# The end of a mixture-of-experts loop: the last blocks' products reordered, the last result stored in two parts, and the third gather's wait narrowed

**Profile.** The page is one execution under the profiler, slowest core; times in us unless marked ns, Lnnn a source line. Parts: engine busy times, 40 slices in busy tenths (PEclk is TensorE's granted clock), DMA queues, the critical chain, the costliest instruction groups (busy, mean ns, idle before and its releaser), DMA issues. The chain is left out here.

```text
span 1305.8 us, 19682 instructions
## 1 busy us (share of the span) xinstructions
PE 1217.2 (93%) x7464; PEld 956.7 (73%) x7464; DVE 609.9 (47%) x1092; ACT 504.3 (39%) x1072; POOL 114.4 (9%) x198
## 2 busy tenths in 40 slices
PE   6999999999989999987888999789999999989997
PEld 4878888888656655655556888569999999956776
DVE  4734673310354555488776333553334333324443
ACT  5722222221455556567665343432222222113221
POOL 2000000000000000000008000021111111003210
PEclk9999999999999999989999999799999999989999
DMA  8623444414367466442448982297887888734431
GB/s 291 207 65 100 148 131 132 133 45 155 121 217 235 159 218 185 152 169 67 140 169 224 264 274 89 87 316 250 275 281 245 260 268 272 244 84 160 161 113 48
DMA packets 101822, 233.65 MB, mean 179 GB/s; under 512 B 23161, under 2 KB 50820, under 8 KB 95599
## 3 DMA queue, kind: packets, MB, share of 16 engines
q1 hardware_dynamic: 79055, 166.50, 37.9%
q0 software_dynamic: 16160, 53.50, 14.1%
q10 hardware_dynamic: 6528, 12.58, 3.7%
HBM read 174.70 MB, written 59.81 MB: 180 GB/s over the span
## 5 line engine op out<-in xcount | busy, mean ns | idle before, releaser
L1845 PE MATMUL moe_gu<-moe_xT,moe_room 128*128 128x208 f32 x1024 | 188.9, 344 | 0.6 <-ACT moe_xT L1959 0.6
L438 PE MATMUL zp<-w_low,x_high 128*128 128x512 f32 x432 | 175.2, 406 | 12.4 <-DVE w_low L586 9.7
L1845 PEld LDWEIGHTS moe_gu<-moe_xT,moe_room 128*128 128x128 f32 x1024 | 182.6, 193 | 2.5 <-ACT moe_xT L1959 0.8
L438 PE MATMUL zp<-w_high,x_high 128*128 128x512 f32 x432 | 171.4, 397 | 0.0
L438 PE MATMUL zp<-w_high,x_low 128*128 128x512 f32 x432 | 171.3, 396 | 0.0
L521 ACT ACTIVATE z<-zp,ssx 128x512 f32<-128x512 f32 x54 | 37.1, 687 | 204.3 <-PE zp L438 204.3
L1033 PE MATMUL heads_turn<-ident,heads_prob 128*128 128x128 f32 x596 | 88.5, 281 | 24.1 <-ACT heads_probT L1109 23.1
L438 PEld LDWEIGHTS zp<-w_low,x_high 128*128 128x128 f32 x432 | 81.8, 189 | 32.7 <-DVE x_low L581 11.9
L2057 DVE COPY moe_y<-moe_yp 104x512 f32<-104x512 f32 x64 | 44.2, 691 | 121.2 <-PE moe_yp L1857 121.2
L1109 ACT ACTIVATE heads_probT<-heads_turn 128x512 f32<-128x512 f32 (+1 forms) x131 | 69.7, 548 | 79.5 <-PE heads_turn L1033 79.3
L438 PEld LDWEIGHTS zp<-w_high,x_high 128*128 128x128 f32 x432 | 81.6, 189 | 19.5
(11 more groups left out here) (341 smaller groups left out, 2109.9 us busy)
## 6 DMA issues: line engine op xcount, KB each, us to landing
moe_room<-in_w_gu SPq DMA_DIRECT2D x16, 2048.0 KB
moe_room<-in_w_ed POOLq DMA_DIRECT2D x16, 1024.0 KB, 11.0
scratch_grouped<-z POOLq DMA_DIRECT2D x32, 416.0 KB, 26.6
scratch_grouped<-moe_y SPq DMA_DIRECT2D x16, 832.0 KB
h<-in_w_in ACTq DMA_DIRECT2D x24, 512.0 KB, 4.8
scratch_qkT<-ring SPq DMA_DIRECT2D x36, 256.0 KB, 2.6
heads_ckT<-in_cache_kT SPq DMA_DIRECT2D x9, 1024.0 KB, 5.1
heads_cv<-in_cache_v SPq DMA_DIRECT2D x9, 1024.0 KB, 4.9
```

Source lines behind the costliest of these rows:

```text
L438: mm = pe.matmul(zp[:, U % 3, :], xs[:, k, n * P:n * P + P], ws[g % 2][:, k, :], start=(k == 0 and i == 0), stop=(k == KD - 1 and i == 2))
L1845: mm = pe.matmul(gu[:, u, side, BS * f:BS * f + BS], wgu[u][:, k, DE * side + P * f:DE * side + P * f + P], xT[u][:, k, :], start=(k == 0 ...
```

**Starting point.**

| what | us |
|---|---|
| median of 3 runs (lowest to highest) | 1305.95 (1301.92 to 1308.19) |
| the profiled execution, its own time | 1307.36 |
| span of that execution in the trace | 1305.8 |
| TensorE busy in it | 1217.2 (93%) |
| gate and up products, line 1845 | 188.9 |
| down products, line 1857, each of its three kinds (x128) | about 52.8 |
| experts' down products, first to last start | 886.7 to 1163.9 |

**Computes.**

```python
def hier_moe(x, ...):                       # x: 1152 tokens x 1024
    ...                                     # top-1 group of 4, then top-2 of its 4 experts: 2 of 16 experts a token
    act = silu(x @ w_eg[e]) * (x @ w_eu[e]) # 1024 -> 256
    return sum over the token's 2 experts of gates * (act @ w_ed[e])     # 256 -> 1024

def finish_layer(h, ...):
    h = h + hier_moe(rms_norm(h, norm_ffn), ...)
    gate = sigmoid(rms_norm(h, norm_ple) @ w_ple_gate)
    return h + (p_i @ w_ple) * gate
```

**Change tried.** In the step "end" the up products of the last block come ahead of the down products of the block before it; the step "past" has the down products of the last block as before. The last block's hidden values get room of their own (`last_high`, `last_low`, over the first half of `xT`), and its result too (`y_last`, the room of `xg`). VectorE makes the last hidden values first and then copies both blocks' results (`take`). The last result is stored in two parts of 104 rows. The first PLE product waits for all but one of the copies from `yp`, the second for all. The first `add` is made in three parts, and the first turning of h waits for its parts. The gather for block 2 waits until block 0 is turned, not until block 1 is. The semaphores `first_gathered` and `half_added` are new.

```diff
@@ -1616,6 +1616,8 @@
         yo = taken[:, :].rearrange("p (u n) -> p u n", u=2)
 
+        with nc.sbuf_tensor("moe_last_hid", [P, 2 * KD * BS], F32R) as last_hid:
+            last_high, last_low = (last_hid[:, FT * BS * i:FT * BS * i + FT * BS] for i in two)
         turned_x = sb("xT", [P, 2 * KD * BS])
         xT = [turned_x[:, KD * BS * u:KD * BS * u + KD * BS].rearrange("p (k n) -> p k n", k=KD) for u in two]
@@ -1630,6 +1632,7 @@
         hid_high, hid_low = (sb(n, [P, FT * BS], F32R) for n in ("hid_high", "hid_low"))
         y = taken[0:ROWS, :].rearrange("p (t n) -> p t n", t=2)
+        y_last = xg
         with nc.sbuf_tensor("moe_late_ple", [P, 4 * D], F32) as late_ple:
             late_pq = [cols(10 * D + D * i, D) if i < 2 else late_ple[:, D * i:D * i + D] for i in range(LATE)]
@@ -1751,8 +1756,9 @@
                         sp.dma_start(block_rows(b - 2), y).then_inc(y_stored, 16)
                     if last == "past":
-                        wait(sp, y_taken, YC * b, own)
-                        sp.dma_start(block_rows(b - 1), y).then_inc(y_stored, 16)
+                        for t in two:
+                            wait(sp, y_taken, YC * b - 2 + 2 * t, own)
+                            sp.dma_start(block_rows(b - 1)[:, t, :], y_last[:, t, :]).then_inc(y_stored, 16)
                 sp.dma_start(wp_first, a["w_ple"].rearrange("(k p) n -> p k n", p=P)).then_inc(first_loaded, 16)
                 sp.dma_start(pT_first, a["pT"][EARLY_PLE:NT].rearrange("i p k n -> p i k n")).then_inc(first_loaded, 16)
@@ -1775,7 +1781,9 @@
                 def gather(b, u):
                     second = isinstance(b, int) and b == 1
-                    if not second:
+                    if isinstance(b, int) and b == 2:
+                        pool.wait_ge(turned, TG)
+                    elif not second:
                         wait(pool, turned, TG * b, pool_turns)
                     pool.tensor_copy(index[:, u, :], table[:, ds(2 * b, 2)]).then_inc(indexed, 1)
@@ -1801,14 +1809,14 @@
                 gather(1, 1)
                 pairs = over_blocks(pool, step)
-                wait(pool, y_stored, 32 * pairs, pool_turns)
+                wait(pool, y_stored, 32 * pairs + 16, pool_turns)
 
                 def gather_rows(n):
...
                         pool.indirect_dma_start(out=rows[n % 2][:, k, :], out_offset=None, in_=dram["grouped"],
                                                 in_offset=bass.IndirectOffsetOnAxis(ap=slots[:, k, n:n + 1], axis=0))\
-                            .then_inc(gathered[n % 2], 16)
+                            .then_inc(first_gathered if n + k == 0 else gathered[n % 2], 16)
 
                 def scale(n):
@@ -1846,14 +1854,14 @@
                     return mm
 
-                def down(b, u, m):
+                def down(b, u, m, high=hid_high, low=hid_low):
                     pe.wait_ge(hidden, b + 1)
                     pe.wait_ge(down_lowered, b + 1)
...
                             wait(pe, y_taken, YC * b + 2 * t + half - 1)
                             for f in range(FT):
-                                for i, (xs, ws) in enumerate(((hid_high, wd_low), (hid_low, wd_high), (hid_high, wd_high))):
+                                for i, (xs, ws) in enumerate(((high, wd_low), (low, wd_high), (high, wd_high))):
                                     mm = pe.matmul(yp[0:ROWS, half, :], xs[:, BS * f + ROWS * t:BS * f + ROWS * t + ROWS],
                                                    ws[u][:, f, 512 * half:512 * half + 512], start=(f == 0 and i == 0),
@@ -1870,9 +1878,14 @@
                         if last != "end":
                             turn(*shift(b, u, m, 1), (2, 3))
-                    if behind(b):
+                    if last == "end":
+                        up(u, 1, 0)
+                        up(u, 1, 1).then_inc(upped, 1)
+                    if last == "past":
+                        down(*shift(b, u, m, -1), last_high, last_low)
+                    elif behind(b):
                         down(*shift(b, u, m, -1))
-                    if last != "past":
+                    if last is None:
                         up(u, 1, 0)
                         up(u, 1, 1).then_inc(upped, 1)
@@ -1886,6 +1899,8 @@
                     pe.wait_ge(p_loaded, 16)
                     for half in two:
+                        if n == 0 and half == 1:
+                            pe.wait_ge(y_taken, 2 * YC * pairs)
                         wait(pe, ple_copied, 2 * n + half - 1)
                         for k in range(KP):
@@ -1893,8 +1908,11 @@
 
                 def turn_rows(n):
-                    pe.wait_ge(added, n + 1)
                     for half in two:
+                        if n == 0 and half == 0:
+                            pe.wait_ge(half_added, 1)
+                        else:
+                            pe.wait_ge(added, n + 1)
                         wait(pe, h_lowered, 2 * (n - 1) + half + 1)
                         for j in range(4 * half, 4 * half + 4):
@@ -1939,7 +1957,7 @@
 
                 pe.wait_ge(wp_loaded, 16)
-                pe.wait_ge(y_taken, 2 * YC * pairs)
+                pe.wait_ge(y_taken, 2 * YC * pairs - 1)
                 for n in range(EARLY_PLE):
                     ple(n)
@@ -1966,8 +1984,9 @@
                         act.activation(sig[:, :], gu[:, uu, 0, 0:FT * BS], ACT.Sigmoid).then_inc(opened, 1)
                         act.wait_ge(multiplied, bb + 1)
-                        wait(act, downed, YC * bb)
-                        act.activation(hid_high[:, :], sig[:, :], ACT.Copy).then_inc(raised, 1)
+                        if last != "past":
+                            wait(act, downed, YC * bb)
+                        act.activation(last_high if last == "past" else hid_high[:, :], sig[:, :], ACT.Copy).then_inc(raised, 1)
                     if last is None:
                         copies(b + 1, 1 - u)
@@ -2039,6 +2058,14 @@
                                .then_inc(split_low, 1)
 
+                def take(b, to):
+                    if to is y:
+                        wait(dve, y_stored, 16 * b)
+                    for t in two:
+                        for half in two:
+                            dve.wait_ge(downed, YC * b + 2 * t + half + 1)
+                            dve.tensor_copy(to[:, t, 512 * half:512 * half + 512], yp[0:ROWS, half, :]).then_inc(y_taken, 1)
+
                 def step(b, u, m, last):
                     if not behind(b):
@@ -2049,19 +2076,32 @@
                         dve.tensor_tensor(sig[:, :], sig[:, :], gu[:, uu, 1, 0:FT * BS], ALU.mult).then_inc(multiplied, 1)
                         dve.wait_ge(raised, bb + 1)
-                        dve.tensor_tensor(hid_low[:, :], sig[:, :], hid_high[:, :].bitcast(F32), ALU.subtract).then_inc(hidden, 1)
-                        wait(dve, y_stored, 16 * bb)
-                        for t in two:
-                            for half in two:
-                                dve.wait_ge(downed, YC * bb + 2 * t + half + 1)
-                                dve.tensor_copy(y[:, t, 512 * half:512 * half + 512], yp[0:ROWS, half, :]).then_inc(y_taken, 1)
+                        if last == "past":
+                            dve.tensor_tensor(last_low, sig[:, :], last_high.bitcast(F32), ALU.subtract).then_inc(hidden, 1)
+                            take(bb - 1, y)
+                            take(bb, y_last)
+                        else:
+                            dve.tensor_tensor(hid_low[:, :], sig[:, :], hid_high[:, :].bitcast(F32), ALU.subtract).then_inc(hidden, 1)
+                        if last is None:
+                            take(bb, y)
                     if last != "past":
                         dve.wait_ge(down_split, b + 1)
                         dve.tensor_tensor(wd_low[u], wd[u], wd_high[u].bitcast(F32), ALU.subtract).then_inc(down_lowered, 1)
 
+                def add_first():
+                    s = Steps(dve, add_chain, 0)
+                    dve.wait_ge(first_gathered, 16)
+                    s.then(dve.scalar_tensor_tensor(out=h[:, 0, :], in0=rows[0][:, 0, :], scalar=gates[:, 0, 0:1],
+                                                    in1=h[:, 0, :], op0=ALU.mult, op1=ALU.add))
+                    dve.wait_ge(gathered[0], 16)
+                    for half, signal in ((0, half_added), (1, added)):
+                        some = slice(512 * half, 512 * half + 512)
+                        dve.scalar_tensor_tensor(out=h[:, 0, some], in0=rows[0][:, 1, some], scalar=gates[:, 1, 0:1],
+                                                 in1=h[:, 0, some], op0=ALU.mult, op1=ALU.add).then_inc(signal, 1)
+
                 def add(n):
                     s = Steps(dve, add_chain, n)
-                    dve.wait_ge(gathered[n % 2], 32 * (n // 2 + 1))
+                    dve.wait_ge(gathered[n % 2], 32 * (n // 2 + 1) - (16 if n % 2 == 0 else 0))
```

(4 more changed lines are left out.)

**Outcome.** New time over old: 0.9929, so faster.

The changed kernel takes 1295.01 us (median of 16 runs, 1292.61 to 1303.63), the kernel before 1305.72 us (16 runs beside them, 1301.22 to 1310.45). The medians lie 10.7 us apart. The ratio, an estimate from all these runs, is 0.9929, 95% interval [0.9914, 0.9945]: 9.3 us less, between 7.2 and 11.2. The profiled execution took 1297.28 us, its span is 1295.5 us, against 1305.8.

A forecast was written before the change was run, and what follows sets the result against it. TensorE was taken as the bound at both places; -5.9 us at the loop's end and -3.7 us at the start sum to -9.6 us, cut to -8.4 for risks: 1297.5 us, range 1293 to 1303.

The forecast's parts named there:

- The idle time, 3.3 us: End of the block loop: TensorE idles 3.3 us while the last hidden values are made; the new order removes it.
- The last down products at the lower clock, 3.0 us: Loop's end: 24 matmuls take 8.51 us instead of 5.55 because the clock fell behind the idle stretch; 3.0 us saved.
- The new pause, 1.1 us: Loop's end: VectorE finishes the hidden values before its first copy, so down products wait about 1.1 us for PSUM.
- The fear of 2.9 us: Loop's end: the new pause costs its clock too, adding 2.9 us; part of the case for a slower kernel.
- The PLE products 0.7 us earlier: Behind the loop: PLE products, which started 0.8 us after the down products behind the last copy, gain 0.7 us.
- TensorE stays the bound behind the loop: Behind the loop: gathered rows come about as much earlier as the PLE products, so the nine tiles behind shift whole.
- The early gather of block 2's rows, 3.7 us: Loop's start: gather goes out some 10 us earlier, removing a 1.85 us wait and the low clock behind it; -3.7 us.
- crowded transfers: Loop's start: transfers are nearly saturated, share 0.97, so part of the early gather's 3.7 us may come back.
- The strongest way to the other side: Early gather delays block 1's weights (+8.0 us) and the end pause costs clock: +1.3 us, 1307.3 us; slower: chance 0.05.

**Why the prediction was right.**

The main cause of the 9.3 us is the new order of the products at the end of the loop over blocks. It takes two things away at once: 3.3 us in which TensorE idled until the last block's hidden values were made, and the half clock at which most of the last down products ran behind that idle time. The stretch from the end of the last block's gate products to the first product behind the loop took 22.4 to 23.8 us with the old order in four traces (mean 23.1), 18.72 us with the new order alone, and 17.95 us in three traces that also have the earlier start of the first product behind the loop. With the new order alone the whole kernel took 1299.93 us against 1304.08, ratio 0.9954 [0.9933, 0.9976]. With everything of the change but the new order the ratio was 0.9969 [0.9953, 0.9985], against 0.9929 [0.9914, 0.9945] with it.

- **The idle time, 3.3 us.** Right. Behind the change the down products of the block before run in it.
- **The last down products at the lower clock, 3.0 us.** The mechanism was right and was shown by itself: with the idle time merely filled by matmuls that nobody reads, the same 24 down matmuls took 5.82 us at a granted clock of 1.00. The size was that of one trace. In five traces with the idle time they took 8.51, 8.48, 7.36, 7.30 and 7.10 us: 1.6 to 3.0 us more than the 5.55 us of a steady step, 2.2 us in the mean. Of this 0.3 us is not the clock's, since it is there at full clock too (5.82 us). The Trainium skill, "TensorE: Matmul & The Clock Gate", section "Part 1: The HAM clock gate", describes the low clock as the state that lack of recent activity brings on; by that rule, the trace agrees: 0.50 of the clock behind 3.3 us of idle time, 1.00 throughout where it was filled.
- **The new pause, 1.1 us.** Measured 0.98 us, from VectorE making the hidden values before its copies. It cost no clock in any of the four traces with the new order: the 36 down matmuls behind it took 8.57 us in each. The fear of 2.9 us, for which part of the sum was taken off, did not come true.
- **The PLE products 0.7 us earlier.** Right: 0.77 us (18.72 against 17.95 us in the stretch, with and without the wait for the last copy), and 0.27 us more, not forecast, because they take 17.18 instead of 17.45 us.
- **TensorE stays the bound behind the loop**, since the gathered rows of the last result come about as much earlier. Right. They were added 0.4 us before TensorE was ready for them in the kernel before and 2.2 us before in the changed one. With the last result stored in one piece the margin is 0.3 us and the chain is the same. So the split store gave nothing by itself.
- **The early gather of block 2's rows, 3.7 us.** This is the term that was mis-sized. The wait of 1.85 us before TensorE turns (transposes) block 2's rows, and the low clock behind it, went, but the prediction held everything else in the first blocks to stay the same. It did not: the first gate products' clock differs from execution to execution (3.08 to 5.91 us for 16 matmuls, whichever kernel), and the slower they are, the later TensorE comes to need the gather: 18.7 to 20.1 us after block 0's first turning in the four executions that waited, 21.4 and 21.5 us in two that didn't, while the late gather landed at 20.4 to 22.0 us in all six. Between the two profiled executions the stretch gave 2.3 us. Over ten traces the means differ by 1.9 us, and in two of six executions the late gather cost nothing. The earlier gather alone measured 0.9982 [0.9963, 1.0]. It also went out 6.4 us after the first turning instead of 12.2, 5.8 us earlier and not 10, for a reason given below, and in the same two executions it landed at 18.3 us instead of 21.9, only 3.6 us earlier. The forecast priced the gather by when it goes out; that crowded transfers could give part of it back was named as a risk only.
- **The strongest way to the other side**, block 1's weights crowded out by the early gather, did not happen: no wait for them in any of the four traces with the early gather.

The sum of 9.6 us was cut to 8.4 us for risks; the time forecast was 1297.5 us, the measured one 1295.01. By the traces' means the change is worth 5.2 (end) + 0.3 (PLE products) + 1.9 (start) = 7.4 us, inside the measured 7.2 to 11.2 but at its low edge. The other 1.9 us of the measured 9.3 are seen in no changed stretch. So it is partly luck that the forecast came this close: two of its terms, the gather's by 1.8 us and the clock's by 0.8, were too large for the average execution, and the measured time was lower than the traces account for. That the two profiled spans differ by 10.3 us is partly chance: 1.8 us arose before any changed code ran. What stays open is whether the early gather gives nearer 1 or 3 us, and where those 1.9 us come from. Six traces against four, taken as they came, don't settle it. The times of kernels with parts of the change don't either, for their intervals are some 5 us wide.

**What to carry to other kernels.**

Where a software pipeline drains, its last step has no neighbour's work to hide the hand-over between engines. Move independent products of the step before behind the last ones of the same engine, even at the price of one more buffer, and count with the idle time also the slower matmuls behind it (here 2.2 us in the mean, behind 3.3 us of idle time). A transfer that goes out earlier among other transfers need not land as much earlier: here 5.8 us became 3.6. A wait seen in one trace, where two racing things meet (a transfer and an engine whose clock varies), has to be looked for in several before it is priced; a span difference between two traces must first be freed of what lies ahead of the changed code.

**What the runs showed that was not expected.**

- **A tiny GpSimd copy waited for VectorE.** In the changed kernel the copy of the gather's index, 104x2 elements, took 3.49 us (timelines of GpSimd and VectorE):

```profile
859.66 3.49 POOL L1788 COPY moe_index<-moe_table 104x2 uint32<-104x2 uint32 x1 [4.85 <-PE moe_tp L1847]
...
855.74 2.07 DVE L2057 SCALAR_TENSOR_TENSOR w_high<-w_gate_raw,norm_ple_cols,moe_wg_high 128x512 fp32r<-128x512 f32 x3
857.73 5.38 DVE L2057 SCALAR_TENSOR_TENSOR w_low<-w_gate_raw,norm_ple_cols,moe_wg_high 128x512 fp32r<-128x512 f32 x8
```

  and in the kernel before, where it came later, 0.18 us:

```profile
870.56 0.18 POOL L1780 COPY moe_index<-moe_table 104x2 uint32<-104x2 uint32 x1 [13.51 <-PE moe_tp L1839]
```

  It ended at 863.15, as VectorE's back-to-back run of operations with two SBUF inputs did (863.11). In the three other kernels with the early gather it took 4.52, 3.44 and 2.84 us, and each time ended within 0.05 us behind that run. The Trainium skill, "GPSIMD Engine Reference", section "Specifications", says that GpSimd's SBUF interfaces are shared with VectorE and contended by instructions with two SBUF inputs; the trace agrees, as far as a coincidence of ends in four traces can. This ate about 3.3 us of the gather's head start. No run here tried it with VectorE idle.
- **Behind the same idle time of 3.3 us the same 24 matmuls took between 1.6 and 3.0 us longer, in five traces.** A price for it taken from one trace can be off by nearly half of it.
